# The experts' down product: two fp32 products or six fp32r passes over split operands

**Trace summary.** How to read it: one execution, slowest core, us unless ns; L and a number is a source line. 1 busy time by engine, 2 the same in 40 slices (tenths; PEclk the granted TensorE clock), 3 DMA queues, 4 the chain that set the end, 5 groups by cost and what they waited for, 6 DMA issues and landing times.

```text
span 1324.6 us, 21407 instructions
## 1 busy us (share of the span) xinstructions
PE 1258.0 (95%) x7551; PEld 1097.8 (83%) x7551; DVE 936.7 (71%) x2249; ACT 501.0 (38%) x1090; POOL 463.2 (35%) x752
## 2 busy tenths in 40 slices
PE   5999999999989999998999998999999979998996
PEld 5999999999989999998777766999788858776752
DVE  5665888888999998864677766243566568776647
ACT  5554222121212112324665554000423247655644
POOL 4700585869783214654000000220011143333320
PEclk9999999999999999999999999999999989999999
DMA  7201142131212321103000221945320258999849
GB/s 261 72 25 45 60 104 73 44 82 36 72 37 103 100 86 51 33 1 100 1 1 17 68 67 34 319 137 175 120 80 33 96 211 302 345 350 336 317 161 393
DMA packets 79313, 163.85 MB, mean 124 GB/s; under 512 B 12401, under 2 KB 47937, under 8 KB 78065
## 3 DMA queue, kind: packets, MB, share of 16 engines
q1 hardware_dynamic: 64977, 128.84, 28.7%
q0 software_dynamic: 12656, 27.62, 6.3%
q10 hardware_dynamic: 1584, 6.10, 1.1%
HBM read 137.86 MB, written 39.21 MB: 134 GB/s over the span
## 4 chain that ended last, share of the span: by engine, by line
PE 78%; DMA 7%; POOL 5%; DVE 4%; ACT 3%; SPq 2%; issue 2%; POOLq 0%; ACTq 0%; DVEq 0%
PE bank L884 11%; PE bank L883 11%; PE bank L885 11%; PE bank L1093 4%; PE bank L1168 3%; PE bank L1287 3%; PE bank L1162 3%; PE bank L1011 2%; PE bank L1075 2%; PE bank L1179 2%; PE bank L1180 2%; PE bank L1181 2%; DMA region_w<-in_wd 2%; DMA region_q<-in_wd 2%; PE bank L1164 2%; DMA region_q<-expert_rows_scratch 2%
## 5 line engine op out<-in xcount | busy, mean ns | idle before, releaser
L1893 DVE MAX8 small<-region_kv 128x8 f32<-128x272 f32 (+4 forms) x241 | 190.2, 828 | 47.6 <-DVE region_kv L1898 47.5
L883 PE MATMUL bank<-h_hi,w_hi 128*128 128x384 f32 (+1 forms) x576 | 196.1, 340 | 0.0
L884 PE MATMUL bank<-h_lo,w_hi 128*128 128x384 f32 (+1 forms) x576 | 196.0, 340 | 0.0
L1898 DVE MATCH_REPLACE8 region_kv<-small,region_kv 128x272 f32<-128x272 f32 (+4 forms) x241 | 195.5, 818 | 0.0
L885 PE MATMUL bank<-h_hi,w_lo 128*128 128x384 f32 (+1 forms) x576 | 194.4, 338 | 0.0
L2246 POOL TENSOR_TENSOR w_lo<-w_stage,w_hi 128x512 fp32r<-128x512 f32 x64 | 80.8, 1295 | 144.7 <-ACT w_hi L1390 144.6
L883 PE MATMUL bank<-w_hi,h_hi 128*128 128x256 f32 x448 | 128.8, 288 | 2.3 <-ACT region_q L1453 2.3
L885 PE MATMUL bank<-w_hi,h_lo 128*128 128x256 f32 x448 | 125.9, 281 | 0.0
L884 PE MATMUL bank<-w_lo,h_hi 128*128 128x256 f32 x448 | 125.8, 281 | 0.0
L885 PEld LDWEIGHTS bank<-h_hi,w_lo 128*128 128x128 f32 x576 | 108.7, 189 | 0.0
L884 PEld LDWEIGHTS bank<-h_lo,w_hi 128*128 128x128 f32 x576 | 108.2, 188 | 0.6
(11 more groups left out here) (345 smaller groups left out, 3156.7 us busy)
## 6 DMA issues: line engine op xcount, KB each, us to landing
w_stage<-in_w_in SPq DMA_DIRECT2D x72, 256.0 KB, 3.3
region_kv<-in_xa SPq DMA_DIRECT2D x16, 512.0 KB, 6.0
region_q<-in_wg SPq DMA_DIRECT2D x12, 512.0 KB
region_q<-in_wu SPq DMA_DIRECT2D x12, 512.0 KB
region_q<-in_wd SPq DMA_DIRECT2D x12, 512.0 KB
region_w<-in_wg SPq DMA_DIRECT2D x10, 512.0 KB
region_w<-in_wu SPq DMA_DIRECT2D x10, 512.0 KB
region_w<-in_wd SPq DMA_DIRECT2D x10, 512.0 KB
```

The source lines that it names most:

```text
L883: mm(out, st_hi(k), mv_hi(k), start=(k == 0), stop=False)
L884: mm(out, st_hi(k), mv_lo(k), start=False, stop=False)
L1893: nc.vector.max(m8[:, q, :], x).then_inc(dve_c, 1)
L1898: nc.vector.match_replace(x, m8[:, q, :], x, TAKEN).then_inc(dve_c, 1)
```

**Timings so far.**

- profiled execution, its own time: 1326.4 us
- its span: 1324.6 us
- TensorE busy: 1258.0 us (95%)
- VectorE busy: 936.7 us (71%)
- ScalarE busy: 501.0 us (38%)
- GpSimd busy: 463.2 us (35%)
- GpSimd fp32r subtraction of 128x512 (L2246, another stage), mean: 1295 ns
- ScalarE cast of 128x1024 in the experts' stage, mean: 1050 ns

**Reference program.**

```python
act = jax.nn.silu(jnp.einsum('bnd,edf->bnef', h, w_g)) * jnp.einsum('bnd,edf->bnef', h, w_u)
out = jnp.einsum('bnef,efd->bnd', act * comb.astype(act.dtype)[..., None], w_d)
# D_MODEL = 1024, N_EXPERTS = 32, D_EXPERT = 128
```

**Modification.** The down weights are split like the others. ScalarE casts them to `d_high` (two buffers), GpSimd writes the rest `d_rest` over the raw weights in their slot. ScalarE writes `actT_hi` in place of `actT`, VectorE writes `actT_lo`. TensorE does three fp32r passes of 512 columns for each half, six in all. Some tiles get places of their own name inside regions that exist already, and some semaphores are merged to free numbers for the two new ones.

```diff
@@ tensor
             def down_of(e):
-                pe.wait_ge(actT_ready, e + 1)
+                par = e % 2
+                pe.wait_ge(actT_ready, 2 * e + 2)
+                pe.wait_ge(dn_low, e + 1)
                 if e >= 2:
                     pe.wait_ge(y_ready, e - 1)
                     pe.wait_ge(y_act, e - 1)
-                down(e % NSLOT, e % 2)
+                for hf in range(2):
+                    out, cs = bank[2 * par + hf][:, :], slice(hf * 512, (hf + 1) * 512)
+                    mm(out, actT_hi[:, par, :], d_high[par][:, cs], start=True, stop=False)
+                    mm(out, actT_hi[:, par, :], d_rest[e % NSLOT][:, cs], start=False, stop=False)
+                    last = mm(out, actT_lo[:, par, :], d_high[par][:, cs], start=False, stop=True)
+                last.then_inc(dn_done, 1)
@@ scalar
+            def down_upper(e):
+                act.wait_ge(ew_in[e % NSLOT], 48 * (e // NSLOT + 1))
+                if e >= 2:
+                    act.wait_ge(dn_done, e - 1)
+                cp(d_high[e % 2][:, :], e_down(e % NSLOT)).then_inc(dn_high, 1)
...
             expert_upper(0)
             expert_upper(1)
+            down_upper(0)
             rows_upper(0)
             for e in range(NE):
...
-                cp(actT[:, e % 2, :], bank[6 + e % 2][:, 2 * P:3 * P]).then_inc(actT_ready, 1)
+                cp(actT_hi[:, e % 2, :], bank[6 + e % 2][:, 2 * P:3 * P]).then_inc(actT_ready, 1)
                 if e >= 1:
                     second_half(e - 1)
+                if e + 1 < NE:
+                    down_upper(e + 1)
             second_half(NE - 1)
@@ vector
+            def act_lower(e):
+                dve.wait_ge(actT_ready, 2 * e + 1)
+                tt(actT_lo[:, e % 2, :], bank[6 + e % 2][:, 2 * P:3 * P], actT_hi[:, e % 2, :].bitcast(F32),
+                   ALU.subtract).then_inc(actT_ready, 1)
...
                 tt(act_rows[:, e % 2, :], silu[:, e % 2, :], bank[6 + e % 2][:, P:2 * P], ALU.mult).then_inc(act_ready, 1)
+                if e >= 1:
+                    act_lower(e - 1)
                 if e + 1 < NE:
                     rows_lower(e + 1)
...
+            act_lower(NE - 1)
             first_half(NE - 1)
@@ gpsimd
+            def down_lower(e):
+                pool.wait_ge(dn_high, e + 1)
+                tt(d_rest[e % NSLOT][:, :], e_down(e % NSLOT), d_high[e % 2][:, :].bitcast(F32), ALU.subtract).then_inc(dn_low, 1)
+
+            down_lower(0)
             for e in range(NE + 1):
...
                     scatter(ysb[:, y % 3, :], heads[:, y, 0:1], y_out[y % 3])
+                if e + 1 < NE:
+                    down_lower(e + 1)
```

More of the change, by code:

```diff
@@ L96, in build @@
         e_rest = [None] * 7
+        d_rest = [None] * 7
+        d_high = [None] * 2
         with ExitStack() as slots_q:
@@ L99, in build @@
                 e_rest[q] = slots_q.enter_context(nc.sbuf_tensor(f"expert_rest{q}", [P, 2, KD, P], F32R))
-                slots_q.enter_context(nc.sbuf_tensor(f"down_of_slot{q}", [P, D], F32))
+                d_rest[q] = slots_q.enter_context(nc.sbuf_tensor(f"down_rest{q}", [P, D], F32R))
         qiS = {}
@@ L125, in build @@
                 qiS[i] = last_index_queries.enter_context(nc.sbuf_tensor(f"index_queries{i}", [P, IH, P], F32R))
+        with ExitStack() as gffn_place:
+            gffn_place.enter_context(nc.sbuf_tensor("residual_first", [P, NT * D], F32))
+            d_high[1] = gffn_place.enter_context(nc.sbuf_tensor("down_high1", [P, D], F32R))
         RK = sb("region_kv", [P, 10240])
@@ L161, in build @@
                 e_rest[q] = slots_h.enter_context(nc.sbuf_tensor(f"expert_rest{q}", [P, 2, KD, P], F32R))
-                slots_h.enter_context(nc.sbuf_tensor(f"down_of_slot{q}", [P, D], F32))
+                d_rest[q] = slots_h.enter_context(nc.sbuf_tensor(f"down_rest{q}", [P, D], F32R))
             rowsT_lo = slots_h.enter_context(nc.sbuf_tensor("rowsT_lo", [P, 2, KD, P], F32R))
+            d_high[0] = slots_h.enter_context(nc.sbuf_tensor("down_high0", [P, D], F32R))
         RH = sb("region_h", [P, 9344])
@@ L170, in build @@
             rowsT_hi = expert_parts.enter_context(nc.sbuf_tensor("rowsT_hi", [P, 2, KD, P], F32R))
-            expert_parts.enter_context(nc.sbuf_tensor("act_and_rows_first", [P, 3584], F32))
+            expert_parts.enter_context(nc.sbuf_tensor("silu_first", [P, 256], F32))
+            actT_hi = expert_parts.enter_context(nc.sbuf_tensor("actT_hi", [P, 2, P], F32R))
+            expert_parts.enter_context(nc.sbuf_tensor("result_rows_first", [P, 3072], F32))
             e_high[1] = expert_parts.enter_context(nc.sbuf_tensor("expert_high1", [P, 2, KD, P], F32R))
+            expert_parts.enter_context(nc.sbuf_tensor("act_rows_first", [P, 256], F32))
+            actT_lo = expert_parts.enter_context(nc.sbuf_tensor("actT_lo", [P, 2, P], F32R))
         RT = sb("region_t", [P, 11392])
@@ L182, in build @@
                 e_rest[q] = slots_w.enter_context(nc.sbuf_tensor(f"expert_rest{q}", [P, 2, KD, P], F32R))
-                slots_w.enter_context(nc.sbuf_tensor(f"down_of_slot{q}", [P, D], F32))
+                d_rest[q] = slots_w.enter_context(nc.sbuf_tensor(f"down_rest{q}", [P, D], F32R))
             e_high[0] = slots_w.enter_context(nc.sbuf_tensor("expert_high0", [P, 2, KD, P], F32R))
@@ L569, in build @@
         x_in = sems("token_rows_in", NX)
-        g1_in = sem("gmix_in")
+        g1_in = sem("gmix_or_gfin_in")
         const_in = sem("const_in")
@@ L602, in build @@
         v_out = sem("v_out")
-        qib_zero = sem("qib_zero")
         kic_in = sem("kic_in")
@@ L688, in build @@
         ov_y = sem("over_y_out")
-        gfin_in = sem("gfin_in")
+        dn_high = sem("down_weights_high")
+        dn_low = sem("down_weights_rest")
         tile_in = x_in + idx_in
@@ L857, in _ @@
             sp.wait_ge(dn_done, NE)
-            sp.dma_start(gfin, a["gfin"]).then_inc(gfin_in, 16)
+            sp.dma_start(gfin, a["gfin"]).then_inc(g1_in, 16)
             for s in range(3):
@@ L1139, in _ @@
                     qk(PG[st + 1], r, m)
-                pe.wait_ge(zero_ready, 2)
+                pe.wait_ge(zero_ready, 3)
                 for j in range(max(nb - 2, 0), nb):
@@ L1446, in evac_tr @@
                 elif kind == "qi":
-                    act.wait_ge(qib_zero, 1)
+                    act.wait_ge(zero_ready, 1)
                     for u in range(2):
@@ L1868, in _ @@
             dve.wait_ge(h_ready, 20)
-            nc.vector.memset(qiB[:, :, :], 0.0).then_inc(qib_zero, 1)
+            nc.vector.memset(qiB[:, :, :], 0.0).then_inc(zero_ready, 1)
             link(nc.vector.memset(sc_s[:, SK:SK + 4], 3.0e38))
@@ L1989, in _ @@
             nc.vector.memset(PTC[CHUNK:P, :, :], 0.0).then_inc(zero_ready, 1)
-            dve.wait_ge(zero_ready, 2)
+            dve.wait_ge(zero_ready, 3)
             q_rest(PG[1])
@@ L2192, in _ @@
                     ts(ysb[:, 0, 512:1024], bank[1][:, :], pos_w_o[:, 1:2], None, ALU.mult).then_inc(y_ready, 1)
-            dve.wait_ge(gfin_in, 16)
+            dve.wait_ge(g1_in, 32)
             def combine(t):
```

**After the run.** Run time stayed within half a per cent, up by 0.3%.

The kernel after takes 1328.47 us (median of 10 runs, 1325.47 to 1329.61), the kernel before 1324.05 us (10 runs, 1321.86 to 1326.24). The ratio is 1.003, 95% interval 1.0022 to 1.0039: the change makes the kernel 2.9 to 5.2 us slower. The two profiled executions have spans of 1326.9 and 1324.6 us, 2.3 us apart. Single executions of one kernel differ by some microseconds, so the traces are used for where a wait arises, and the repeated runs for how much it costs.

A forecast was written before the change was run, and what follows sets the result against it. TensorE was taken to bound the experts' stage early, transfers from about 1150 us. Early gain about 0, then plus 1.5 us for weights, 2 for a gather, less 0.5: plus 3, 1325.5 us, 8 in 10 between 1319.5 and 1333.

The forecast's parts named there:

- three outcomes: Whole kernel against before: faster by over 0.2%, chance 0.20; within 0.2%, 0.36; slower by over 0.2%, 0.44.
- TensorE sheds 0.3 us per expert, and most of that goes again in a wait of 0.25 us for the activation rest: Early experts: down product falls from 1.72 to about 1.4 us, but waits some 0.25 us for VectorE's late activation rest.
- The transfers bind the middle, so early savings are waited away: From about 1150 us DMA, 94% busy at 343 GB/s, sets the pace; TensorE's earlier savings gain about 0, perhaps 1 us.
- The 7 us from expert to expert: Transfer-bound part of the experts' stage: experts were said to come 7 us apart while ScalarE waits for weights.
- A chain of 2.3 us behind late weights: ScalarE's eviction, cast and next SiLU precede VectorE's rest: down product about 2.3 us later; 1.5 us added in last experts.
- 0.4 us each time: Behind late weights, the shorter down product was to get back 0.4 us of its 2.3 us later start.
- 2 us for one late gather in the last experts: GpSimd's 2.6 us subtraction sends gathers out 2.5 us later; one late gather in the last experts adds 2 us.
- 0.5 us back at the last product: At the last down product of the experts' stage, 0.5 us was to be subtracted from the added time.
- the chain stays within the slack of the transfers: Way to not slower: transfers hide chain and late gathers, last five experts keep TensorE's shorter pace; 1321 us, no separate chance.

**Why the prediction came true in its total and not in all its steps.**

The kernel became slower by 2.9 to 5.2 us. The forecast was plus 3 us, with a chance of 0.44 for slower by over 0.2%: the likeliest of its three outcomes, but less likely than not. The main cause is this: the down product now needs the activation rest, the low part of the activations, and VectorE takes that only after ScalarE's eviction, its cast of the down weights and the next expert's SiLU. While the weights of further experts are still arriving, most of that wait is hidden. Behind the last weights it is not: the stretch from the cast of the last gate weights to the last scatter grew from 12.97 to 15.90 us. With this rest taken earlier on VectorE, and all other work kept, the kernel took 1323.87 us where the kernel before took 1324.60 (ratio 0.9997, interval 0.9986 to 1.0008). With the rest left out it took 1324.73 against 1323.74. In single traced executions the earlier rest makes the stage 2.7 us shorter, 1.2 of it behind the last weights; where the remainder is regained is not shown.

Point by point:

- **TensorE sheds 0.3 us per expert, and most of that goes again in a wait of 0.25 us for the activation rest.** The saving is there: where TensorE does not wait, the down product fell from 1.72 to 1.50 us and the period from 5.58 to 5.48 us. The estimate of six passes, 1.4 us, left out that the first is followed by the second only after 0.34 us. The wait was named wrongly. From expert 1 to expert 10 three weight loads wait for the rest, 0.8 us in all, and no down product before that of expert 14 does. What TensorE waits for there is gathered rows, four times, 3.2 us in all. These experts came 5.84 us apart, where it was 5.57 before.
- **The transfers bind the middle, so early savings are waited away.** It held for the middle: expert 27 stands at the same time in both traces, 1254.5 us, with the DMA engines 93% busy at 340 GB/s from 1180 to 1220 us. (The 7 us from expert to expert were read from one pair of casts; from expert 13 to expert 30 the mean is 6.3 us.) It did not hold fully as a reason for no loss ahead of the end. With the change in experts 0 to 27 alone the kernel was still 0.15% slower (0.04 to 0.27%), and no trace line names where.
- **A chain of 2.3 us behind late weights.** The chain was read rightly: from the last gate cast to the down product of expert 29 it took 4.44 us instead of 2.31, so 2.1 us more. Its share in the sum, 1.5 us, was too small. It does not come once: the products of experts 29, 30 and 31 all wait for the rest (0.60, 0.89 and 0.93 us), and the lag at the transpose of the activations of expert 31, counted from the last gate cast, is 2.7 us. What the shorter product was to give back, 0.4 us each time, is 0.2.
- **2 us for one late gather in the last experts.** This step failed. GpSimd's subtraction took 2.42 us, near the 2.6 of the forecast, and it did delay the gathers: TensorE waited 8.7 us for gathered rows over the stage instead of 3.2. But none of these waits lies behind the last weights, and with the subtraction taken away the kernel took 1327.80 us, still 0.29% above the one before. The wait only changed its name: TensorE waited 20.3 us for the activation rest instead of 12.2.
- **0.5 us back at the last product.** This step failed too. From the transpose of the last activations to the last scatter it took 4.42 us instead of 4.18. ScalarE's copy had the rounded part ready, then VectorE finished the eviction of expert 30 and took the rest, so the shorter product started later.

So the total, plus 3 us, was near the measured plus 4 by luck: an undersized chain and a gather that cost nothing made up for each other. In absolute terms 1325.5 us was forecast and 1328.47 measured; 1.5 us of that distance is the starting point, 1322.52 us from 3 runs, where 10 runs give 1324.05. The forecast's other outcome, that the chain stays within the slack of the transfers, failed above all at the end of the stage, where the change in the last four experts alone cost 0.31%.

**What to carry to other kernels.**

A cheap instruction (0.28 us here) that a product waits for must be placed where its input is ready, not where it is handy in the loop. Follow it through the queue of each engine that stands ahead of it, and do so again for the last rounds, where no transfer hides the chain. Before moving a cast into a gap, ask which buffer it writes and who still reads it: casting the down weights ahead of the next gate weights looked free here, closed a loop and cost 1.5%. And when a trace shows two waits on one engine, taking the one away may only lengthen the other; test it with the whole time.

**What the runs showed of the hardware.**

VectorE's subtraction with both operands in SBUF does not run beside GpSimd's. Timelines of VectorE and GpSimd of the kernel after (L2174 is VectorE's subtraction, L2501 GpSimd's, L2481 the gather):

```profile
1107.49 2.59 DVE L2174 TENSOR_TENSOR expert_rest<-region_q,expert_high 128x1024 fp32r<-128x1024 f32 x2
...
1114.03 2.35 DVE L2174 TENSOR_TENSOR expert_rest<-region_q,expert_high 128x1024 fp32r<-128x1024 f32 x2
```

```profile
1105.43 2.42 POOL L2501 TENSOR_TENSOR down_rest<-region_w,down_high 128x1024 fp32r<-128x1024 f32 x1
...
1108.02 1.82 POOL L2481 DMA_INDIRECT region_t<-ffn_input_scratch,small_i  x1 [0.17 <-issue]
...
1113.76 1.03 POOL L2481 DMA_INDIRECT region_t<-ffn_input_scratch,small_i  x1 [0.16 <-issue]
```

GpSimd's ends at 1107.85, 0.36 us after VectorE's pair began, and that pair takes 2.59 us where the undisturbed one takes 2.35. Elsewhere in this trace an overlap of 0.49 us goes with 2.72 us. The second to start loses most of the overlap, while GpSimd's, where it starts first, keeps to its 2.42 us. The Trainium skill, "SBUF — State Buffer", section "SBUF: two separate sides", says that a VectorE instruction with two SBUF inputs and a GpSimd instruction that reads SBUF exclude each other, and that the later one waits; this trace agrees.

GpSimd's gather is slowed by the same VectorE work. In this trace it takes 1.82 to 2.01 us in 14 of 32 cases, each time with VectorE's pair begun before it, as at 1108.02 (one more such case takes 1.24 us), and 1.02 or 1.03 us where the pair begins after it, as at 1113.76. In the kernel before nearly all gathers take 1.0 us: without GpSimd's subtraction they came at times when VectorE's pair was not running. So part of the gathers' delay is this meeting and not the subtraction's own 2.42 us. Neither shows in the total here, since without GpSimd's subtraction the kernel took 1327.80 us.
